# A two-layer decoder step on one core: the opening rearranged, from the token transposes to the first delta head

## The chip, the cores and the metric

The kernel runs on one core of a Trainium2 chip, in one launch. The metric is the device time of that core in microseconds (us): the median of three runs of the whole program.

## What is computed

One inference step of a two-layer decoder, for a prompt of 1024 tokens and 8 sampled sequences of 8 tokens, 1024 features wide, all in float32. Layer 0 is a gated DeltaNet mixer and an MLP, then come a shared K/V projection and, in layer 1, differential attention and a second MLP. The change lies in the beginning of layer 0's mixer. Cut to that:

```python
def delta_mixer(x, s0, conv_buf, w_in, conv_w, a_log, dt_bias, o_norm, w_out, chunk):
    proj = x @ w_in                                   # x: rmsnorm(hidden, ln_mix[0])
    qkv, conv_new = causal_conv(proj[..., :A_CONV_W], conv_buf, conv_w)
    qkv = jax.nn.silu(qkv)
    z = proj[..., A_CONV_W:A_CONV_W + A_V_W]
    b = proj[..., A_CONV_W + A_V_W:A_CONV_W + A_V_W + A_HEADS]
    a = proj[..., A_CONV_W + A_V_W + A_HEADS:]
    q = l2norm(qkv[..., :A_QK_W]) * (A_DK ** -0.5)    # per head
    k = l2norm(qkv[..., A_QK_W:2 * A_QK_W])
    beta = jax.nn.sigmoid(b)
    g = -jnp.exp(a_log) * jax.nn.softplus(a + dt_bias)
    o, s_fin = gated_delta_rule(q, k, v, g, beta, s0, chunk)
```

## The kernel before

**Layout.** Features lie on the partitions and tokens along the rows. The 1088 tokens come in as nine tiles of 128 (the last has 64), and as columns they fall into three groups of 364, 364 and 360. Every float32 product is made of three: each operand is split into a high part (`x_hi`, `w_hi`) and the rest (`x_lo`, `w_lo`), and `slab_products` (L203) sums high by high, low by high and high by low. A *slab* is 1024 input features by 128 output columns of a weight, 72 products in all (8 blocks of features `k`, 3 kinds, 3 token groups). Slab n uses slot n % 2 of two sets of buffers: SP loads it (`load_slab`, when slab n-2 has been split), GpSimd multiplies it by the norm's gain (`scale_slab`, L183), ScalarE writes `w_hi` (`hi_slab`, L189; when slab n-2 has been used), VectorE writes `w_lo` (`lo_slab`, L193).

**Order.** Nothing is scheduled by a planner: each engine has one queue, written out by hand in the functions `start_*`, `gates_*` and `delta_window_*`, and engines wait on semaphores (`Steps`).

**Opening.** `start_sync` issues the identity, four token tiles, 20 small constants and rows, and then tiles 4 to 8 as the four buffers `XIN` come free. `start_tensor` waits for all constants and transposes each tile into two PSUM banks (L307). For each tile ScalarE sums squares (L346), copies the banks to `x_hi` (L351) and VectorE takes `x_lo` (L384) and builds a diagonal matrix (L378), of which TensorE makes row sums (`sum_bcast`, L331). Then parameter rows, conv weights and the sampled conv state are transposed, and only then does SP issue the weights of the gates and the first slab (`gates_sync`).

**Gates.** `gates_tensor` runs the 72 products of a 128-column slab that holds `b` and `a` of all heads (L484), goes back to tokens by nine transposes (L491), and after a chain of small VectorE and ScalarE steps makes running sums and totals by 18 products of 8 columns (L496, L499; 36 instructions) and one more (L502).

**First window.** `delta_window_*(None, 0)` runs head 0's slabs q, k, v and z one after the other into PSUM banks 0 to 2. After each of q, k and v VectorE empties the banks into a conv input (`evacuate`, L1179 to L1189), runs four taps (`conv_tap`, L1155, L1157); ScalarE applies SiLU (L941, with table loads for SiLU and back, L336); `act_norm` squares (L929), TensorE sums (`pe_norm`, L698), ScalarE takes log and exponential, and `qk_normed` (L1196) scales q or k. Then `delta_pre_tensor` (L709, L719) begins head 0's delta rule, and the loop over heads follows.

## Time and profile before

| what | value |
|---|---|
| median of 3 runs | 3517.68 us (3509.05 to 3520.74) |
| span of the profiled execution, first to last instruction | 3506.3 us |
| time of the profiled execution outside its span | not recorded; the fastest of the three runs is 2.75 us above the span, the median 11.4 us |
| TensorE busy | 3292.3 us, 94% of the span |
| mean granted TensorE clock | 0.973 of full speed |
| delta rule of head 0 begins on TensorE | 140.03 us into the span |

The profile is one execution. Times count from the span's first instruction. TensorE is busy nearly all the time, so what an idle stretch of it costs is read in that stretch. A matmul row names the output and both inputs; "x18" counts instructions, and a plain float32 product shows as two.

### The profile page before, as it was taken

How to read it: one execution, taken by the hardware profiler on the slowest of the kernel's cores; microseconds unless marked ns; L12 is line 12 of the kernel's file. 1: busy time of each engine (PE TensorE's matmuls, PEld its weight loads, DVE VectorE, ACT ScalarE, POOL GpSimd, SP SyncE). 2: the span in 40 equal slices, each digit the busy share in tenths (PEclk: the TensorE clock that was granted, in tenths of full speed). 3: DMA queues.
4: the chain of work that ended last, by engine and by line, in shares of the span. 5: the costliest groups of instructions: out<-in, count | busy, mean ns of one | idle time of the engine just before them, and what ended most of it. 6: DMA issues, size and time to landing. Idle time of an engine off the chain costs nothing. (4 is left out here: it accounts for less than half of the span.)

```text
span 3506.3 us, 59936 instructions
## 1 busy us (share of the span) xinstructions
PE 3292.3 (94%) x23951; PEld 3147.2 (90%) x23951; DVE 1518.9 (43%) x2295; ACT 1131.2 (32%) x2096; POOL 611.6 (17%) x421
## 2 busy tenths in 40 slices
PE   5899889888979999999999999999989999999998
PEld 4888878887869999999999888888879999999998
DVE  2545555555537232222224555555557222322222
ACT  3444444445431211111113354444451311111111
POOL 0212221222112311222113000000002311122210
PEclk7999999999979999999999999999999999999999
DMA  2010101011001111111111222222211111111111
GB/s 88 20 38 21 38 26 33 26 33 32 27 20 42 43 43 49 49 43 43 49 43 37 84 64 63 68 60 59 60 32 43 48 43 43 49 49 43 43 48 64
DMA packets 255565, 157.90 MB, mean 45 GB/s; under 512 B 10016, under 2 KB 252082, under 8 KB 255282
## 3 DMA queue, kind: packets, MB, share of 16 engines
q1 hardware_dynamic: 255306, 154.08, 15.2%
q8 instruction: 208, 3.41, 0.4%
q14 instruction: 51, 0.42, 0.0%
HBM read 133.39 MB, written 18.42 MB: 43 GB/s over the span
## 5 line engine op out<-in xcount | busy, mean ns | idle before, releaser
L203 PE MATMUL ps<-x_hi,w_hi 128*128 128x364 f32 (+1 forms) x2304 | 544.3, 344 | 3.6 <-issue 2.6
L203 PE MATMUL ps<-x_lo,w_hi 128*128 128x364 f32 (+1 forms) x2304 | 508.6, 329 | 0.0
L203 PE MATMUL ps<-x_hi,w_lo 128*128 128x364 f32 (+1 forms) x2304 | 507.6, 329 | 0.0
L193 DVE TENSOR_TENSOR w_lo<-w_raw,w_hi 128x1024 fp32r<-128x1024 f32 x200 | 288.4, 1442 | 474.3 <-ACT w_hi L189 474.3
L189 ACT ACTIVATE w_hi<-w_raw 128x1024 fp32r<-128x1024 f32 x200 | 211.7, 1059 | 817.2 <-PE ps L203 593.4
L183 POOL TENSOR_TENSOR w_raw<-w_raw,params 128x1024 f32<-128x1024 f32 x120 | 235.6, 1964 | 1226.1 <-DMA w_raw<-in_w_in_a 451.8
L203 PEld LDWEIGHTS ps<-x_hi,w_hi 128*128 128x128 f32 x2304 | 395.9, 189 | 31.7 <-issue 12.3
L203 PEld LDWEIGHTS ps<-x_lo,w_hi 128*128 128x128 f32 x2304 | 400.2, 189 | 0.0
L203 PEld LDWEIGHTS ps<-x_hi,w_lo 128*128 128x128 f32 x2304 | 400.0, 189 | 0.0
L1636 DVE TENSOR_TENSOR acc<-ps,acc 128x1092 f32<-128x1092 f32 x128 | 165.6, 1294 | 435.4 <-PE ps L203 435.4
L203 PE MATMUL ps<-hidden_hi,w_hi 128*128 128x364 f32 (+1 forms) x1536 | 339.3, 329 | 0.0
L203 PE MATMUL ps<-hidden_hi,w_lo 128*128 128x364 f32 (+1 forms) x1536 | 338.4, 328 | 0.0
L203 PE MATMUL ps<-hidden_lo,w_hi 128*128 128x364 f32 (+1 forms) x1536 | 338.4, 328 | 0.0
L1656 POOL TENSOR_TENSOR hidden_lo<-tmp,hidden_hi 128x1092 fp32r<-128x1092 f32 x64 | 162.8, 2544 | 798.4 <-ACT hidden_hi L1605 798.4
L203 PEld LDWEIGHTS ps<-hidden_lo,w_hi 128*128 128x128 f32 x1536 | 266.4, 189 | 0.0
L203 PEld LDWEIGHTS ps<-hidden_hi,w_hi 128*128 128x128 f32 x1536 | 266.2, 188 | 0.0
L203 PEld LDWEIGHTS ps<-hidden_hi,w_lo 128*128 128x128 f32 x1536 | 266.1, 188 | 0.0
L1603 ACT ACTIVATE tmp<-tmp 128x1092 f32<-128x1092 f32 x64 | 71.6, 1118 | 416.0 <-DVE tmp L1625 416.0
L1625 DVE SCALAR_TENSOR_TENSOR tmp<-ps,rstd 128x1092 f32<-128x1092 f32 x64 | 82.9, 1295 | 243.2 <-PE ps L203 234.9
L1896 PE MATMUL ps<-x_hi,w_hi 128*128 128x364 f32 (+1 forms) x504 | 175.9, 349 | 3.7 <-DVE mix L2412 3.5
L1896 PE MATMUL ps<-x_hi,w_lo 128*128 128x364 f32 (+1 forms) x504 | 165.2, 328 | 0.0
L1896 PE MATMUL ps<-x_lo,w_hi 128*128 128x364 f32 (+1 forms) x504 | 165.0, 327 | 0.0
(365 smaller groups left out, 5121.5 us busy)
## 6 DMA issues: line engine op xcount, KB each, us to landing
w_raw<-in_w_up SPq DMA_DIRECT2D x64, 512.0 KB, 3.9
w_raw<-in_w_down SPq DMA_DIRECT2D x64, 512.0 KB, 3.4
w_raw<-in_w_in_a SPq DMA_DIRECT2D x32, 512.0 KB, 4.1
w_raw<-in_w_kv SPq DMA_DIRECT2D x16, 512.0 KB, 3.8
cache_pages<-in_cache_k SPq DMA_DIRECT2D x128, 64.0 KB, 1.9
cache_pages<-in_cache_v SPq DMA_DIRECT2D x128, 64.0 KB, 1.9
x_in<-in_x_prompt SPq DMA_DIRECT2D x8, 512.0 KB, 4.0
state_sample<-in_state_delta SPq DMA_DIRECT2D x8, 512.0 KB, 4.0
```

The source lines that it names most:

```text
L183: nc.gpsimd.tensor_tensor(RAW[s.slot][:, :, :], RAW[s.slot][:, :, :], gain(g).unsqueeze(2).to_broadcast([P, KC, P]), ALU.mult).then_inc(w_ ...
L189: nc.scalar.activation(WH[s.slot][:, :, :], RAW[s.slot][:, :, :], ACT.Copy).then_inc(w_hi.sem, 1)
L193: nc.vector.tensor_tensor(WL[s.slot][:, :, :], RAW[s.slot][:, :, :], WH[s.slot][:, :, :].bitcast(F32), ALU.subtract).then_inc(w_lo.sem, 1)
L203: mm = nc.tensor.matmul(PS[:, bank + g, 0:WIDTH[g]], wt, x[:, k, g * GRP:g * GRP + WIDTH[g]], start=(k == 0 and t == 0), stop=(k == chunks ...
L1603: nc.scalar.activation(t, t, ACT.Square).then_inc(self.hid.sem, 1)
L1625: nc.vector.scalar_tensor_tensor(grouped(TMP[up][:, :]), banks(3 * op), 0.0, grouped(RSTD[:, :]), ALU.max, ALU.mult).then_inc(self.free.se ...
L1636: nc.vector.tensor_tensor(grouped(ACC[:, m, :]), banks(3 * ((op + a) % 2)), grouped(ACC[:, m, :]), ALU.add).then_inc(self.free.sem, 1)
L1656: nc.gpsimd.tensor_tensor(HID[par][1][:, s, :], TMP[up][:, :], HID[par][0][:, s, :].bitcast(F32), ALU.subtract).then_inc(self.lo.sem, 1)
L1896: mm = nc.tensor.matmul(PS[:, bank, 0:WIDTH[g]], w[s.slot][:, k, :], x[:, k, g * GRP:g * GRP + WIDTH[g]], start=(k == 0 and t == 0), stop= ...
```

## The change

The tokens get nine buffers of their own, in the space of `MIX`, and SP issues them with head 0's q and k slabs between them; the constants, rows and the gates' weights follow. The gain of the first norm comes in its own small row, so that GpSimd can scale slab 0 early. TensorE transposes token tiles a half at a time into banks 6 and 7. Slab q's products of token group 0 go between the halves of tiles 3 to 5, slab k's between those of tiles 6 to 8 (`unit_products`, one bank for each slab and group: q in 0 to 2, k in 3 to 5). The other groups follow, with the small transposes between them. ScalarE's sums of squares are put behind the copies, and the row sums are products of a broadcast column with the identity instead of a diagonal matrix. The gates' products come after slab v and run into the z slab; the transposes back to tokens become nine products of 16 columns, the 18 small products four. `first_window_*` takes the place of `delta_window_*(None, 0)`. The loop over heads and all that follows are as before.

```diff
...
+        const(IDENT[:, :], np.eye(P, dtype=np.float32), "c_ident", g_in)
+        sp.dma_start(GROWS[:, :], ln_mix[0].rearrange("(k c) -> k c", c=P)).then_inc(g_in, 16)
+        token_tile(sp, 0)
+        in_load(sp, 0)
+        token_tile(sp, 1)
+        token_tile(sp, 2)
+        token_tile(sp, 3)
+        in_load(sp, 1)
+        for t in range(4, U):
+            token_tile(sp, t)
...
+        def group(s, g, ks):
+            if 0 in ks:
+                pe.wait_ge(w_lo.sem, w_lo.at(s.n))
+                pe.wait_ge(t_lo.sem, t_lo.at(2 * (3 * g + 2) + 1))
+            return unit_products(s, 3 * s.n + g, g, ks)
...
+        for t in range(3, 6):
+            tile_half(t, 0)
+            group(q, 0, (range(0, 1), range(3, 4), range(6, 7))[t - 3])
+            tile_half(t, 1)
+            group(q, 0, (range(1, 3), range(4, 6), range(7, 8))[t - 3])
...
+        group(q, 1, range(KC))
...
+        group(k, 1, range(KC))
...
+        group(q, 2, range(KC)).then_inc(w_used.sem, 1)
+        pe.wait_ge(n_ln.sem, n_ln.at(1))
+        pe.wait_ge(t_ss.sem, t_ss.at(U - 1))
+        token_sum(U - 1, 6, 0).then_inc(t_bc.sem, 1)
...
+        group(k, 2, range(KC)).then_inc(w_used.sem, 1)
...
+        return nc.tensor.matmul(PS[:, bank, x * P:x * P + w], SSC[0:w, t:t + 1].to_broadcast([w, P]), IDENT[0:w, 0:w],
+                                start=True, stop=True)
...
+    def first_window_tensor(pe):
+
+        v, z = in_slab(0, 2), in_slab(0, 3)
+        pe.wait_ge(w_lo.sem, w_lo.at(v.n))
+        pe.wait_ge(a_ev.sem, a_ev.at(0, 3))
+        slab_products(v, 0, XH, XL, range(KC), KC).then_inc(w_used.sem, 1)
+        for k in range(KC):
+            if 2 <= k < 5:
+                pe_norm(pe, q_pe, q_sq, q_ln, 0, k - 2)
+            gates_products(pe, k)
+        pe.wait_ge(w_lo.sem, w_lo.at(z.n))
+        for k in range(KC):
+            if k == 1:
+                gates_to_token(pe)
...
+            if k == 5:
+                gates_sums(pe)
...
+    def first_window_vector(dve):
+        lo_slab(dve, in_slab(0, 2))
...
+        evacuate(dve, 0, 0)
+        for w in range(TAPS):
+            conv_tap(dve, None, 0, 0, w)
+        evacuate(dve, 0, 1, base=3)
+        gates_weight_vector(dve)
+        for w in range(TAPS):
+            conv_tap(dve, None, 0, 1, w)
+        lo_slab(dve, in_slab(0, 3))
+        evacuate(dve, 0, 2)
+        for w in range(TAPS):
+            conv_tap(dve, None, 0, 2, w)
+        qk_normed(dve, 0, 0)
+        gates_vector(dve)
+        head_copies(dve, 0)
+        evacuate(dve, 0, 3)
+        qk_normed(dve, 0, 1)
...
```

TensorE's queue at the token tiles. Before, each tile (`x_in`) is transposed as a whole, with the row sums of the tile ahead behind it:

```order
L307 MATMUL ps<-ident,x_in_68 128x128 [waits x_lo_and_y_copied_by_vector,x_in3]
L307 MATMUL ps<-ident,x_in_68 128x128 x7
L331 MATMUL ps<-diag_76,ones 128x128 [waits x_diag]
L307 MATMUL ps<-ident,x_in_65 128x128 [waits x_lo_and_y_copied_by_vector,x_in0]
L307 MATMUL ps<-ident,x_in_65 128x128 x7
L331 MATMUL ps<-diag_77,ones 128x128 [waits x_diag]
```

Now, at the fourth tile (`x_in_100`) and the first half of the fifth:

```order
L374 MATMUL ps<-ident,x_in_100 128x128 [waits x_lo_and_y_copied_by_vector,x_in3]
L374 MATMUL ps<-ident,x_in_100 128x128 x3
L2035 MATMUL ps<-x_hi,w_hi_54 128x364 [waits x_lo_and_y_copied_by_vector,w_lo]
L2035 MATMUL ps<-x_lo,w_hi_54 128x364
L2035 MATMUL ps<-x_hi,w_lo_56 128x364
L374 MATMUL ps<-ident,x_in_100 128x128 [waits x_lo_and_y_copied_by_vector]
L374 MATMUL ps<-ident,x_in_100 128x128 x3
...
L374 MATMUL ps<-ident,x_in_101 128x128 [waits x_lo_and_y_copied_by_vector,x_in0]
```

The row sums have left this place, and products of slab q stand between the halves, the first of them behind a wait for `w_lo`.

ScalarE's queue from the first slab's split on, before (the gates' exponentials stand ahead of the SiLU of q):

```order
L507 ACTIVATE w_ba_hi<-w_ba_raw 128x1024 [waits gate_pool]
L510 ACTIVATE rstd<-ps 128x1024 [waits x_sum_bcast]
...
L941 ACT_TABLE_LOAD
L941 ACTIVATE q_t<-q_t 128x1088 [waits conv_taps]
L336 ACT_TABLE_LOAD
L189 ACTIVATE w_hi_55<-w_raw_53 128x1024 [waits w_used,w_scaled]
L929 ACTIVATE squares<-q_t 128x1092 [waits silu_done]
```

Now, from the v slab's split on:

```order
L189 ACTIVATE w_hi_54<-w_raw_52 128x1024 [waits w_used,w_scaled]
L1044 ACT_TABLE_LOAD
L1044 ACTIVATE q_t<-q_t 128x1088 [waits conv_taps]
L596 ACTIVATE w_ba_hi<-w_ba_raw 128x1024 [waits gate_pool]
L189 ACTIVATE w_hi_55<-w_raw_53 128x1024 [waits w_used,w_scaled]
L1044 ACTIVATE k_t<-k_t 128x1088 [waits conv_taps]
L432 ACT_TABLE_LOAD
L1032 ACTIVATE squares<-q_t 128x1092 [waits silu_done]
```

The squares of q, which TensorE's sums for q's norm wait for, now stand behind the SiLU of k, and that waits for k's four conv taps.

VectorE's queue at the end of the first window, now (`head_scalars_all` and `gate` are the gates' tables; before, all the gates' steps stood ahead of the q slab's evacuation):

```order
L656 TENSOR_SCALAR head_scalars_all<-head_scalars_all 128x8x9 [waits gate_scalar,gate_vector]
L657 MEMSET head_scalars_all 64x8 [waits gate_vector]
L658 MEMSET q_decayed 128x64
L1322 TENSOR_SCALAR sample_decay<-sample_decay_all 128x8 [waits gate_vector]
L1323 TENSOR_SCALAR head_scalars<-head_scalars_all 128x54
L1290 TENSOR_TENSOR z_silu<-ps,rstd 128x364 [waits w_used,o_gated]
L1290 TENSOR_TENSOR z_silu<-ps,rstd 128x364 x2
L1318 SCALAR_TENSOR_TENSOR k_t<-k_t,head_rstd 128x1092 [waits qk_rstd]
```

The z slab's evacuation stands behind a gates' step that waits for ScalarE.

## Rows read from the trace of the kernel before

**Rows 1.** The page of the profile: its first line.
```profile
span 3506.3 us, 59936 instructions
```

**Rows 2.** Busy time by stretch: stretch, us, each engine's busy us, clock, DMA share, GB/s.
```profile
core 0: us, PE busy (x) PEld busy (x) DVE busy (x) ACT busy (x) POOL busy (x), PEclk, DMA share, GB/s
0.00:13.25 13.25, 0.00 (x0) 0.00 (x1) 0.33 (x7) 2.43 (x3) 0.20 (x4) 1.00 0.69 233
...
0.00:52.40 52.40, 16.51 (x118) 14.62 (x118) 18.52 (x40) 24.72 (x47) 6.79 (x7) 0.83 0.46 143
52.40:82.70 30.30, 24.14 (x119) 23.58 (x120) 4.22 (x16) 1.04 (x5) 1.90 (x1) 0.73 0.02 5
82.70:139.30 56.60, 54.29 (x305) 51.41 (x304) 27.62 (x62) 18.70 (x25) 3.28 (x2) 0.97 0.11 29
```

**Rows 3.** Order of time, TensorE, 12 to 40: start, us, instructions [idle before <-releaser].
```profile
13.25 3.68 PE L307 MATMUL ps<-ident,x_in 128*128 128x128 f32 x16 [13.25 <-DMA batch_mask<-c_batch]
...
27.86 1.06 PE L307 MATMUL ps<-ident,x_in 128*128 128x128 f32 x8 [0.72 <-DVE x_lo L384]
...
34.14 2.55 PE L323 MATMUL ps<-ident,state_conv_rows 24*128 24x24 f32 x24
```

**Rows 4.** Order of time, TensorE, gates and first window.
```profile
52.44 1.27 PE L484 MATMUL ps<-x_hi,w_ba_hi 128*128 128x364 f32 x3 [15.75 <-DVE w_ba_lo L542]
...
58.66 0.66 PE L484 MATMUL ps<-x_lo,w_ba_hi 128*128 128x364 f32 x3
...
74.61 4.01 PE L496 MATMUL ps<-head_scalars_all,inc 128*128 128x8 f32 x18 [4.57 <-DVE head_scalars_all L566]
...
98.49 0.66 PE L203 MATMUL ps<-x_hi,w_hi 128*128 128x364 f32 x3
98.99 0.65 PE L203 MATMUL ps<-x_lo,w_hi 128*128 128x364 f32 x3
...
112.87 0.78 PE L698 MATMUL ps<-squares,ones 128*128 128x364 f32 x2
113.20 0.94 PE L203 MATMUL ps<-x_hi,w_hi 128*128 128x364 f32 x3
...
140.03 2.25 PE L709 MATMUL ps<-ident,head_scalars 128*128 128x128 f32 x18 [0.79 <-DVE z_silu L1168]
```

**Rows 5.** Order of time, ScalarE, the opening and the first window.
```profile
4.89 1.06 ACT L346 ACTIVATE sq_token<-x_in 128x1024 f32<-128x1024 f32 x1 [2.85 <-DMA x_in<-in_x_prompt]
...
46.65 1.06 ACT L189 ACTIVATE w_hi<-w_raw 128x1024 fp32r<-128x1024 f32 x1 [9.27 <-POOL w_raw L183]
...
104.55 1.12 ACT L941 ACTIVATE q_t<-q_t 128x1088 f32<-128x1088 f32 x1 [5.89 <-DVE q_t L1157]
105.68 1.28 ACT L336 ACT_TABLE_LOAD   x1
...
110.13 1.10 ACT L929 ACTIVATE squares<-q_t 128x1092 f32<-128x1092 f32 x1
...
144.14 0.98 ACT L954 ACTIVATE decay_beta_t<-decay_t,head_scalars 128x128 f32<-128x128 f32 x3
```

**Rows 6.** Order of time, VectorE, the first window.
```profile
85.51 1.23 DVE L193 TENSOR_TENSOR w_lo<-w_raw,w_hi 128x1024 fp32r<-128x1024 f32 x1
...
96.23 0.98 DVE L1179 TENSOR_TENSOR conv_in_prompt<-ps,rstd 128x364 f32<-128x364 f32 x2 [9.40 <-PE ps L203]
...
98.03 0.75 DVE L1155 TENSOR_SCALAR q_t<-conv_in_prompt,conv_w_head 128x1024 f32<-128x1024 f32 x1
...
104.43 0.17 DVE L1176 COPY conv_in_sample<-state_conv_t 128x24 f32<-128x24 f32 x1
...
139.34 1.42 DVE L1168 TENSOR_TENSOR z_silu<-ps,rstd 128x364 f32<-128x364 f32 x3 [8.03 <-PE ps L203]
140.68 1.28 DVE L1196 SCALAR_TENSOR_TENSOR k_t<-k_t,head_rstd 128x1092 f32<-128x1092 f32 x1
```

**Rows 7.** Order of time, GpSimd, 30 to 170: the first slab's scaling.
```profile
44.72 1.89 POOL L183 TENSOR_TENSOR w_raw<-w_raw,params 128x1024 f32<-128x1024 f32 x1 [44.26 <-DMA w_raw<-in_w_in_a]
```

More of the change, by code:

```diff
@@ new lines, in program @@
+    CWH = keep.tensor("conv_w_head", [P, TAPS, 3])
+    TAIL = keep.tensor("conv_tail", [P, 3, 27])
+    TAILT = keep.tensor("conv_tail_t", [27, 3, P])
+    g_in = nc.alloc_semaphore("ident_and_mix_gain_in")
+    c_in = nc.alloc_semaphore("constants_in")
+    r_in = nc.alloc_semaphore("rows_in")
+    x_in = [nc.alloc_semaphore(f"x_in{i}") for i in range(4)]
+    s_tr = Steps(nc, "start_transposed")
+    s_cp = Steps(nc, "start_copied")
+    t_tr = Steps(nc, "xy_transposed")
+    t_hi = Steps(nc, "x_hi_and_y_copied_by_scalar")
@@ L450, in program, with start_gpsimd @@
+    def start_gpsimd(pool):
+        pool.wait_ge(s_cp.sem, s_cp.at(0))
+        scale_slab(pool, Slab(0), G_MIX0)
+        scale_slab(pool, Slab(1), G_MIX0)
+        pool.wait_ge(gp, 80)
+        nc.gpsimd.tensor_tensor(WBR[:, :, :], WBR[:, :, :],
+                                gain(G_MIX0).unsqueeze(2).to_broadcast([P, KC, P]), ALU.mult).then_inc(g_pool.sem, 1)
+        scale_slab(pool, Slab(2), G_MIX0)
+        scale_slab(pool, Slab(3), G_MIX0)
     gp = nc.alloc_semaphore("gate_in")
@@ L493, in gates_tensor, with head_cols, gates_sums @@
         mm.then_inc(g_pe.sem, 1)
+    def head_cols(bank):
+        return PS[:, bank, 0:H * U].rearrange("p (h u) -> p h u", u=U)
+    def gates_sums(pe):
         pe.wait_ge(g_dve.sem, g_dve.at(10))
[L495 to L500 removed]
+        for bank, prompt, sample in ((4, INC[:, 0, :], INC[:, 3, :]), (5, ONES[:, :], BO8[:, :])):
+            nc.tensor.matmul(head_cols(bank)[:, :, 0:U - 1], prompt, HSA[:, :, 0, 0:U - 1], start=True, stop=True)
+            nc.tensor.matmul(head_cols(bank)[:, :, U - 1:U], sample, HSA[:, :, 0, U - 1:U], start=True, stop=True)
@@ L575, in gates_vector @@
         nc.vector.memset(HSA[NS:P, :, 0, U - 1:U], NEG)
-        for i in range(2):
-            nc.vector.memset(RP[i][:, 0:TAPS - 1], 0.0)
-        for i in range(3):
-            nc.vector.memset(QKV[i][:, T:UW], 0.0)
         step(nc.vector.memset(QD[:, T:UW], 0.0))
@@ L667, in delta_sync @@
         if g is not None:
-            for s in range(3):
+            for s in range(3) if h is not None else (2,):
                 load_slab(sp, in_slab(g, s), w_in_a[0, :, ds(s * D + g * P, P)].rearrange("(k p) c -> p k c", p=P))
@@ L1294, in delta_all_tensor @@
     def delta_all_tensor(pe):
[L1295 to L1296 removed]
+        first_window_tensor(pe)
         def body(h):
```

526 lines of the change are left out of this document (282 added, 244 removed).

## The prediction

> **What bounds the kernel now.** I read the page first: one core, span 3506.3 us [rows 1]. TensorE bounds nearly all of it, so a change to the opening is worth the TensorE idleness or slowness that it takes out before head 0's delta rule, at 140.03 us [rows 4]; what follows is unchanged code and moves as a block. Then busy time by stretch [rows 2]: of the first 52.40 us TensorE is busy 16.51; the gates, 52.40 to 82.70, run at a mean clock of 0.73; only the first window, 82.70 to 139.30, is dense (54.29 of 56.60). Then the order of time. Until 13.25 TensorE waits for the last constant [rows 3], though token 0 had landed when ScalarE began on it at 4.89 [rows 5]. Until 52.44 it waits for the gates' weights, which SP had issued late (15.75 us idle, [rows 4]), and a chain of small steps holds it again until 74.61. The reader is to see three holes, none filled by work that depends on what is waited for.
>
> **Unit prices.** At the full clock three products of 364 columns take 0.50 us (98.49 to 98.99, [rows 4]): 3.97 us for a slab's 24 products of one token group, 11.9 for a slab, 1.49 for one block `k`. The gates' first three, after an idle stretch, show 1.27 against 0.66 for those at 58.66: half speed, 1.2 for 2.4 GHz. Between the two rows lie 6.2 us, a loss of up to 3.1 for a start from idleness; I write 2.7 [rows 4]. A sum for a norm costs 0.33 (112.87 to 113.20), and the next three products last 0.94 instead of 0.66: 0.61 in all [rows 4].
>
> **The change, part by part, as the new path.**
>
> *Start to tile 3.* The wait for constants goes. Token 0 lands about 0.4 later than 4.89 [rows 5], for one more small issue ahead of it: 5.3. In the first 13.25 us 233 GB/s were moved, 3.1 MB [rows 2]; tokens 0 to 3 and slab 0 are 2.6 MB, there by some 12 us. Slab 0, second in line, is there at 7.5, scaled at 9.4 (1.89, [rows 7]), split high behind the four copies of tokens 0 and 1 (near 12.3; 1.06, [rows 5]), split low at 13.5 to 14 (1.23, [rows 6]). VectorE's `x_lo` of tile 2 stands behind that, and tile 3 needs its bank: **15.0**. Bounds: 13 (the DMAs come as fast as tokens alone) and 18.
>
> *Tiles 3 to 8 with 48 products.* Eight transposes 1.06 [rows 3]: six tiles 6.0 (the last is narrow), 48 products 7.9. 13.9, and 2.7 for the clock, since the first transposes of before took 3.68 for 16 [rows 3]. ScalarE has for each tile two copies and a sum of squares, about 2.3 us together, just under TensorE's 2.6, with the slab split between: I allow 1.4 for waits. **33.0.** Bounds: 30 (clock up by then) and 42 (half clock to the end).
>
> *The rest of q and k.* Four groups of 24 products, 15.9; 24 small transposes 2.55 [rows 3]; eight row sums at 0.25 (18 instructions are nine such products, 2.25 for L709, [rows 4]) 2.0; the other small ones 0.7: 21.2, **54.2**. The waits here (rows, conv weights, sums of squares) end earlier: five sums of squares after 33 take 6.7, until 40, ahead of their use near 42.
>
> *To slab v.* q's last product ends near 50.2. Then the last row sum, log and exponential of `rstd` (1.4), the split of slab v (1.06 and 1.23, [rows 5, 6]), the evacuation of q (96.23 to 98.03 less its tail copies, 1.6, [rows 6]): v starts at **56.0**, an idle time of 1.8 that did not exist before, since `first_window_tensor` waits for all three banks. SP, GpSimd: slabs 2 and 3 are issued behind the gates' weights, by 30, long before.
>
> *Slab v, gates' products.* 11.9, to 67.9; two blocks of the gates, 70.9. Now the first sum for q's norm waits for the squares of q. VectorE: taps of q 98.03 to 104.43 less one `w_lo`, 5.3 [rows 6], to 61.6; evacuation of k 1.8; split of the gates' weights, behind SiLU of q (1.12) and their high part (1.06), 65.1 with a memset; taps of k 5.3, 70.4. ScalarE: SiLU of k 1.12, table 1.28, squares 1.10 [rows 5]: 73.9, with hand-offs 74.4. TensorE stands **3.5 us** (bounds 2 and 5.5). After 4.57 us without work, the 8-column products from 74.61 ran in a stretch of mean clock 0.73 [rows 2, 4], so I charge a second 2.7. Behind the waiting product are the other six blocks, so z too. 74.4 + 8.9 + 3 x 0.61 + 2.7 = **87.8**.
>
> *Slab z with the gates' rest.* z 11.9; nine products of 16 columns, 18 instructions, at 4.01/18 = 0.22 slow or 0.11 fast [rows 4]: 2.0; tail transposes 0.25; five gate sums of ten instructions 1.2, where 37 instructions stood; three sums 1.85. 17.2, **105.0**. The gates' chain from transposed `b`, `a` to the sums was idle 4.57 plus the reads [rows 4]; here it has three blocks and the tail, 4.8, and one more block, 6.2, before TensorE asks: hidden, and if it were not, 1 us.
>
> *The end.* VectorE's z evacuation now stands behind a gates' step that waits for ScalarE's last five exponentials, and these stand behind k's log and exponential. Counted from the last norm sum (103.5): 0.5 + 1.1 + 0.9, then VectorE's copies 0.7: the evacuation starts at 106.7 instead of right after z. With 1.42 and 1.28 [rows 6] k is ready at **109.4**; before, at 141.96. ScalarE still has both SiLUs and two table loads, as before, where its first exponential of head 0 began at 144.14 [rows 5]; here at about 111.5, so it holds nothing longer.
>
> **Sum.** 141.96 - 109.4 = 32.6. Some twenty hand-offs on the path cost a few hundredths each that I have not listed: 31 us net. On the profiled execution that is 3506.3 to 3475.3. Its time outside the span isn't recorded; the runs go from 3509.05 to 3520.74, median 3517.68, so I take the difference from the median: **3486.7**. The bounds of the steps, set against each other, give gains of 24 to 37, and the median of three runs may sit 5.8 away (half the spread of before).
>
> **The rivals.**
>
> *The clock stays low while tokens are transposed.* For: the first 16 transposes took 3.68, 0.23 each, and the products between them are few. Against: from the third tile on eight took 1.06, with only a small sum between the tiles [rows 3]. If TensorE stayed at 1.2 GHz to the end of tile 8, the 13.9 us cost 11.4 more instead of 2.7, and group q 1 pays a start of 2.7: gain 31 - 11 = 20, 3497.7. The Trainium skill ("TensorE: Matmul & The Clock Gate", Part 4) says that transposes do not count as TensorE work for the clock gate; by that rule this rival holds, but the 1.06 of this trace speaks against it.
>
> *The gates' steps come out into the open.* The change moves a serial chain beside dense products; if q's squares and the last exponentials come 5 us later each than I work out (VectorE's queue is the one in which everything stands behind everything), the gain is 21 or less: 3497. Against: the VectorE rows are the same operations on the same shapes.
>
> *The change does not put tokens in flight as it says.* Tiles 4 to 8 still wait, in SP's queue, for tiles 0 to 3 to land; if these or the rows come late, TensorE stands after tile 3. At 233 GB/s [rows 2] 5.4 MB are there by 26 us, tile 8 is needed near 30. It would cost a few us, 3490.
>
> *Slower.* One mechanism: TensorE never gets back to 2.4 GHz between the many short waits. Everything from 15 us on, 78 us of work at full speed, would cost 0.8 times as much again, 62 less the 8 I already charge: 54 against 31, 3541. It decides from about 38 us of full-speed work done at the half clock. Against it: the dense gate products of before recovered within 6 us [rows 4], and here 33 to 68 us is dense but for one short wait.
>
> **How the numbers follow.** Forecast with its bounds 0.76 (SP's rival within it); low clock among the transposes 0.10; gates in the open 0.08; a mixture that leaves under 10.5 us (0.3%, about what a measurement of this kernel can tell from no change) 0.04; slower 0.02. The range for 8 in 10: gains of 24 to 37 give 3480.7 to 3493.7, with the run-to-run part 3474 to 3499, which takes in the first rival's middle. Faster 0.94, same 0.04, slower 0.02.
>
> **What would show it.** Right: transposes from 5.3; first slab products near 15 to 17; v near 56; a TensorE wait of 2 to 5 us for the squares of q near 71; L786, the old L709, near 107 instead of 140.03. Wrong: clock 0.5 from 15 to 33; a z evacuation more than 3 us after z; head 0's delta rule starting after 116.

## The result, and the profile after

The changed kernel takes 3482.28 us (median of 4 runs, 3475.50 to 3484.93) against 3514.45 for the kernel before (4 runs, 3509.05 to 3520.74): a ratio of 0.9913, 95% interval 0.9898 to 0.9928. The forecast was 3486.7 us, range 3474 to 3499, so the sign, the range and the size hold: 32.2 us gained, 31 forecast. Two of the forecast's parts do not hold, and they nearly cancel: the opening gained some 38 us (35 in one trace of three, where the clock fell), and some 6 were lost again in code that the change does not touch. That the sum came out within 1.2 us is luck.

The page's first line, answering [rows 1]; this execution took 3480.69 us, so 1.8 lie outside the span:

```profile
span 3478.9 us, 59870 instructions
```

Busy time by stretch, as [rows 2] (stretch, its length, each engine's busy time with instructions, granted clock, DMA share, GB/s):

```profile
0.00:15.00 15.00, 6.75 (x28) 5.44 (x29) 5.71 (x18) 5.99 (x9) 4.22 (x6) 1.00 0.87 310
15.00:31.42 16.42, 15.38 (x96) 13.96 (x94) 8.96 (x14) 11.51 (x21) 4.16 (x3) 1.00 0.74 214
31.42:53.23 21.81, 20.74 (x142) 19.83 (x143) 3.65 (x14) 11.54 (x21) 1.90 (x1) 1.00 0.00 1
53.23:68.38 15.15, 15.15 (x90) 14.85 (x90) 14.49 (x28) 3.72 (x4) 0.00 (x0) 1.00 0.01 2
68.38:71.27 2.89, 0.00 (x0) 0.00 (x0) 2.82 (x10) 2.81 (x3) 0.00 (x0) 1.00 0.00 0
71.27:82.14 10.87, 10.87 (x60) 10.17 (x61) 5.96 (x9) 2.54 (x4) 0.00 (x0) 1.00 0.00 0
82.14:102.16 20.02, 17.67 (x110) 16.39 (x110) 5.63 (x22) 7.22 (x18) 1.90 (x1) 1.00 0.20 55
```

The holes of before are gone. TensorE (the first busy figure) idles 8.3 of the first 15 us, then 2.1 in 38 us, 2.89 in one piece, and 2.35 at the end: 15.6 us in 102.16. In the stretches of before it idled 35.89 of 52.40, 6.16 of 30.30 and 2.31 of 56.60, 44.4 us in 139.3 [rows 2]. The rest of the gain is busy time: 94.9 us before, 86.6 after, over the same stretches; in before the gates ran at a mean clock of 0.73 there [rows 2].

In order of time, TensorE, answering [rows 3, 4] (start, busy us, instructions, in brackets the idle time before them and what ended it):

```profile
5.08 1.97 PE L374 MATMUL ps<-ident,x_in 128*128 128x128 f32 x8 [2.10 <-DMA x_in<-in_x_prompt]
...
15.14 0.65 PE L2035 MATMUL ps<-x_hi,w_hi 128*128 128x364 f32 x1
15.59 0.51 PE L2035 MATMUL ps<-x_lo,w_hi 128*128 128x364 f32 x1
...
19.44 0.33 PE L2035 MATMUL ps<-x_lo,w_hi 128*128 128x364 f32 x1
...
31.42 0.22 PE L399 MATMUL ps<-ident,param_rows 36*128 36x36 f32 x1 [0.32 <-DVE x_lo L510]
...
53.23 0.73 PE L203 MATMUL ps<-x_hi,w_hi 128*128 128x364 f32 x3 [1.08 <-DVE conv_in_sample L1305]
...
71.27 0.88 PE L775 MATMUL ps<-squares,ones 128*128 128x364 f32 x2 [2.89 <-ACT squares L1032]
...
83.69 2.18 PE L578 MATMUL ps<-ident,ba_features 128*128 128x16 f32 x18
...
102.16 2.24 PE L786 MATMUL ps<-ident,head_scalars 128*128 128x128 f32 x18 [2.35 <-DVE z_silu L1290]
```

VectorE at the end of the opening, where its last step on the gates stands behind ScalarE's exponentials, and then ScalarE's first exponential of head 0 (144.14 before, [rows 5]):

```profile
100.77 0.20 DVE L656 TENSOR_SCALAR head_scalars_all<-head_scalars_all 128x72 f32<-128x72 f32 x1 [6.73 <-ACT sample_decay_all L614]
...
101.48 1.42 DVE L1290 TENSOR_TENSOR z_silu<-ps,rstd 128x364 f32<-128x364 f32 x3
```
```profile
105.40 0.99 ACT L1057 ACTIVATE decay_beta_t<-decay_t,head_scalars 128x128 f32<-128x128 f32 x3
```

L786, the old L709, starts at 102.16 instead of 140.03: 37.9 us; the exponential comes 38.7 earlier. From there the program is the same. Yet the spans differ by 27.4 us. To see where 11 us went, I took the start of each of VectorE's 200 weight splits (`w_lo`, counted from 0) in both traces: the lead is 38.2 us at slab 5, 38.1 at slab 108 (the loop over heads, the projection and the first MLP between them), 29.8 at slab 132 (the attention) and 28.9 at the last. The experiments had to say whether that loss belongs to the change.

### The profile page after: what moved, and what is told of

Read it like the earlier page. It is cut to its first block and busy times, and to the rows that moved or that the text cites. A ratio compares the mean times of both kernels' runs of the same rounds, so it can differ in the third digit from the quotient of the medians.

```text
span 3478.9 us, 59870 instructions
## 1 busy us (share of the span) xinstructions
PE 3289.4 (95%) x23933; PEld 3144.7 (90%) x23933; DVE 1506.6 (43%) x2284; ACT 1131.0 (33%) x2096; POOL 614.5 (18%) x421
## 5 line engine op out<-in xcount | busy, mean ns | idle before, releaser
L203 PE MATMUL ps<-x_hi,w_hi 128*128 128x364 f32 x2262 | 530.9, 342 | 4.4 <-issue 2.3
L203 PE MATMUL ps<-x_lo,w_hi 128*128 128x364 f32 x2262 | 498.5, 328 | 0.7 <-issue 0.7
L203 PE MATMUL ps<-x_hi,w_lo 128*128 128x364 f32 x2262 | 495.9, 327 | 0.0
L203 PEld LDWEIGHTS ps<-x_hi,w_hi 128*128 128x128 f32 x2262 | 386.2, 188 | 30.5 <-issue 10.6
L203 PEld LDWEIGHTS ps<-x_lo,w_hi 128*128 128x128 f32 x2262 | 391.5, 188 | 1.3 <-issue 1.3
L203 PEld LDWEIGHTS ps<-x_hi,w_lo 128*128 128x128 f32 x2262 | 390.8, 188 | 0.0
L1795 POOL TENSOR_TENSOR hidden_lo<-tmp,hidden_hi 128x1092 fp32r<-128x1092 f32 x64 | 162.8, 2544 | 798.7 <-ACT hidden_hi L1744 798.7
L2035 PE MATMUL ps<-x_hi,w_hi 128*128 128x364 f32 (+1 forms) x552 | 193.7, 351 | 5.3 <-DVE mix L2551 5.1
L2035 PE MATMUL ps<-x_lo,w_hi 128*128 128x364 f32 (+1 forms) x552 | 181.3, 329 | 0.0
L2035 PE MATMUL ps<-x_hi,w_lo 128*128 128x364 f32 (+1 forms) x552 | 181.3, 328 | 0.0
```

Source lines behind the costliest of these rows:

```text
L203: mm = nc.tensor.matmul(PS[:, bank + g, 0:WIDTH[g]], wt, x[:, k, g * GRP:g * GRP + WIDTH[g]], start=(k == 0 and t == 0), stop=(k == chunks ...
L1795: nc.gpsimd.tensor_tensor(HID[par][1][:, s, :], TMP[up][:, :], HID[par][0][:, s, :].bitcast(F32), ALU.subtract).then_inc(self.lo.sem, 1)
L2035: mm = nc.tensor.matmul(PS[:, bank, 0:WIDTH[g]], w[s.slot][:, k, :], x[:, k, g * GRP:g * GRP + WIDTH[g]], start=(k == 0 and t == 0), stop= ...
```

## The experiments

All but the controls start from the changed kernel. Since whole runs of one kernel spread over 10 us and more, I read each edit first by its landmarks in the opening, then by its time.

### The same kernels again

No edit: before once more, and the changed kernel twice.

> The kernel of before once more, unchanged, as a control for the attention stage. In the profiled pair the lead of the changed kernel was about 38 us from the fifth weight slab that VectorE splits to the 108th, and 27 us at the end: of the 11 us given back, 8 lie between the 108th and the 132nd slab, where the attention of the heads stands (681.7 us before, 690.0 us after). Theory A, executions of one and the same code differ there by several us because the granted clock dips at other moments: this run's stretch differs from 681.7 us by 2 us or more. Rival B, the change itself lengthens the attention: this run gives 681.7 us within 2 us. The opening (to the first product of the first token tile's second stage at 140.0 us) should repeat within 1 us by either.

> The changed kernel once more, unchanged, timed in three rounds, as the other half of the control. Theory A (the attention stage varies by itself): the stretch from the 108th to the 132nd slab differs from 690.0 us by 2 us or more, or falls into the range of the two runs of before; the opening repeats within 1 us (first product behind the gates at 102.2 us, first exponential of head 0 at 105.4 us). Rival B (the change lengthens the attention): 690 us within 2 us, and the kernel of before stays near 681.7. The ratio should come out near 0.991 either way; a ratio by the opening alone would be 0.989 (38 of 3515 us).

> The changed kernel a third time, unchanged, beside the two runs below on one chip. Theory A (a kernel's time moves by up to some 10 us with the moments at which the clock dips, opening alike): the median falls between 3475 and 3488 us; the stretch of the attention (108th to 132nd slab, 690.0 and 680.5 us in the two traces so far) lies anywhere between 680 and 690 us; and the three norm sums behind the wait of 2.9 us on TensorE run either at full rate (gates done at 82.1 us) or at half (84.9), as the two traces so far show one of each. Rival B (the two traces differed by accident of one sort that does not repeat): the numbers are those of one of them within 0.5 us.

Measured: 3515.02 us (one run); 3481.59 (ratio 0.9919, 0.9897 to 0.9941); 3478.01 (0.9904, 0.9884 to 0.9924). The attention, slab 108 to 132, in before, before again, the changed kernel and its second trace (stretch, its length, TensorE's busy time, clock, DMA share, GB/s):

```profile
1981.86:2663.52 681.66, 655.31 (x4462) 0.96 0.21 56
```
```profile
1984.29:2668.62 684.33, 656.91 (x4462) 0.96 0.21 55
```
```profile
1943.73:2633.72 689.99, 661.24 (x4462) 0.95 0.20 55
```
```profile
1950.71:2631.21 680.50, 653.67 (x4462) 0.96 0.21 56
```

The changed kernel gives the longest and the shortest of the four, 683.4 in its third trace, and 680.5 to 690.5 over all traces of this study. The clock goes with it: in the second trace four slabs at clock 1.00 take 103.88 us, in the first the same four take 108.08 at 0.97. The 8 us given back in the attention are the scatter of this stage: before itself moved by 2.7 us between its two traces, the changed kernel by 9.5, and theory A holds on this stage in all three controls.

The second trace shows something else. TensorE's norm sums behind the wait for q's squares, where the first trace has the row at 71.27 shown above:

```profile
71.27 1.58 PE L775 MATMUL ps<-squares,ones 128*128 128x364 f32 x2 [2.90 <-ACT squares L1032]
...
75.37 1.42 PE L775 MATMUL ps<-squares,ones 128*128 128x364 f32 x2
```

The code and the wait are the same, but the second execution runs at half rate for some 6 us: the granted clock is 0.50 from 71 to 77 us there, 1.00 in the first. Z's first product, behind the gates', comes 2.8 us later (84.94 against 82.14), and so does all behind it; so the opening did not repeat within 1 us, as I had expected. Of the eight traces that hold this wait of 2.9 us, two show the fall, this one and that of the gates in the open below, where the half rate lasted some 4 us and cost 1.6.

### Squares of q earlier

```
+        act.wait_ge(a_si.sem, a_si.at(0))
+        nc.scalar.activation(SQ[:, :], QKV[0][:, 0:TP], ACT.Square).then_inc(q_sq.sem, 1)
...
-        act.wait_ge(a_si.sem, a_si.at(0))
-        act_norm(act, q_sq, q_pe, q_ln, 0, QKV[0][:, 0:TP], 1.0)
+        norm_log(act, q_pe, q_ln, 0, 1.0)
```

> The changed kernel with one edit: ScalarE squares q before it splits the z slab and takes the SiLU of k, in place of after both. It tests the term of the new wait: TensorE was idle for 2.9 us ahead of q's first norm sum, at 68.3 us. Theory 1 (the wait is the late squares and nothing else, and behind it TensorE runs without slack): the idle is gone, and every landmark on TensorE behind it, the end of the z products (99.8) and the first product behind the gates (102.2) among them, comes 2.5 to 3 us earlier; the first exponential of head 0 comes 2 to 3 us earlier than 105.4. Rival 2 (another chain ends just as late): the idle shrinks, but the z slab's split on ScalarE is now late, or the chain of exponentials and logs on ScalarE ends at its old time, and the landmarks behind move by less than 1 us. The whole run moves by 0 to -3 us, which the attention's own spread may hide.

```profile
68.16 0.78 PE L775 MATMUL ps<-squares,ones 128*128 128x364 f32 x2
```

The row has no bracket: the wait is gone. Z's first product comes at 78.99 where it came at 82.14, 3.2 us earlier. The products of z then fell to half rate at 83.8 for some 3 us, without any wait before them, and from z's first product to the one behind the gates (L786) it took 21.6 us in place of 20.0. So the first exponential of head 0 came at 103.80, 1.6 earlier, or 3.1 with that fall taken off. Theory 1 holds: the wait is the late squares alone, and TensorE's path has no slack behind it. The run took 3477.34 us (0.9898, 0.9877 to 0.9919), not told apart from the changed kernel by time alone.

### The gates' rest in the open

```
+        gates_to_token(pe)
+        gates_sums(pe)
         for k in range(KC):
-            if k == 1:
-                gates_to_token(pe)
...
-            if k == 5:
-                gates_sums(pe)
```

> The changed kernel with the gates' tail put in the open: the products that turn the gates by token and the sums of decays stand ahead of all products of z, in place of between them. It undoes the cover that the prediction named for these. In the changed kernel the turn takes 2.18 us of TensorE at 83.69 us and the sums 1.06 us at 92.2 us, with no idle ahead of either. Theory 1 (the z products hide the chain of VectorE and ScalarE between them): TensorE is now idle for the length of that chain, 6 to 10 us, the first product behind the gates comes that much later than 102.2 us, and the run is 6 to 10 us slower than the changed kernel. Rival 2 (VectorE's and ScalarE's work on the gates sets the first exponential of head 0 anyway, whatever TensorE does): TensorE's landmark moves, the first exponential by less than 3 us. If the granted clock falls in the new idle, some us more.

```profile
84.70 3.07 PE L578 MATMUL ps<-ident,ba_features 128*128 128x16 f32 x18 [1.48 <-DVE ba_features L632]
91.78 0.69 PE L588 MATMUL ps<-head_scalars_all,inc 128*128 128x64 f32 x2 [4.01 <-DVE head_scalars_all L649]
...
113.38 2.25 PE L786 MATMUL ps<-ident,head_scalars 128*128 128x128 f32 x18 [2.35 <-DVE z_silu L1288]
```

The chain between z's products costs 5.5 us of idleness in the open, and the clock fell in it (0.50 from 86 to 98 us) and behind the wait for the squares too. L786 comes 11.2 us later than 102.16, 8.4 later than in the trace that also paid the first fall. Theory 1 holds on the landmarks, and rival 2 does not, for the first exponential moves by as much; but the idleness is just under the 6 us that theory 1 named, and the half rate adds the rest. The cover that the forecast named is real. The run took 3486.53 us (0.9921, 0.9900 to 0.9943), 5 above the changed kernel beside it and so under the 6 to 10 of theory 1, and the two intervals overlap.

### The two halves of the change apart

First without the products between the transposes, then without the freedom of the loads:

```
-        for t in range(3, 6):
+        for t in range(3, U):
             tile_half(t, 0)
-            group(q, 0, (range(0, 1), range(3, 4), range(6, 7))[t - 3])
             tile_half(t, 1)
...
+        group(q, 0, range(KC))
+        group(k, 0, range(KC))
```

> The changed kernel with one part undone: no product of q's and k's first slabs stands between the transposes of token tiles 3 to 7; both slabs stand whole behind the last transpose. In the changed kernel the products begin at 15.1 us and the last group ends at 31.5 us; 16 us of TensorE hold 15.3 of work. Theory 1 (the products between the transposes fill TensorE while the split tokens of the next tile are still being made): TensorE is idle between the tiles, the last product of k's first slab ends 3 to 6 us later than 31.5, everything behind moves with it, the first exponential of head 0 comes 3 to 6 us later than in the two runs of the changed kernel (105.4 and 108.2). Rival 2 (the pace is set by ScalarE's and VectorE's splits and the groups only move): the last product ends within 1.5 us of 31.5. Besides, if the clock rises later because the transposes come with longer pauses, another 2 to 3 us are lost.

```profile
24.89 1.94 PE L374 MATMUL ps<-ident,x_in 128*128 128x128 f32 x8 [0.65 <-DVE x_lo L505]
...
28.86 0.67 PE L2030 MATMUL ps<-x_hi,w_hi 128*128 128x364 f32 x1
29.33 0.51 PE L2030 MATMUL ps<-x_lo,w_hi 128*128 128x364 f32 x1
```

TensorE in this stretch (stretch, its length, busy time, clock, DMA share, GB/s):

```profile
15.00:28.86 13.86, 10.16 (x46) 1.00 0.76 215
```

All transposes stay at half rate, 1.94 for eight up to the last full tile, though the wait between most tiles is only 0.65, and the products behind them begin at half rate too. V's first product comes at 60.80 in place of 53.23, 7.6 us later, and L786's counterpart at 109.71: theory 1, with its extra for the clock. 3490.34 us (0.9935, 0.9918 to 0.9952), by time alone not told apart from the changed kernel. The products between the transposes are thus worth 7.6 us, by two effects: they fill the waits, and the rate comes up with them. TensorE idles 3.7 us in the row above, 1.0 in the changed kernel's from 15.00 to 31.42; so my estimate is some 2.7 us for the waits and the larger rest, 4.9, for the rate. Theory 1 had it the other way round.

```
+            sp.wait_ge(t_tr.sem, t_tr.at(2 * (t - 4) + 1))
```

> The changed kernel with the other part undone: the load of token tile t (4 and above) is issued only when the transposes of tile t-4 are done, as if only four token buffers were there. In the changed kernel these tiles are issued between 5.1 and 11.7 us and are transposed from 14.4 us on. Theory 1 (with the products between the transposes, a tile is wanted only every 3.3 us, so the holding is hidden): the transposes of the last tile and the end of the groups move by 0 to 1.5 us from 31.5 us. Rival 2 (own buffers are what makes the opening short): the load of tile 4 is issued at about 7 us, the next ones as the transposes end, the landing takes 4 to 8 us from there, tiles 5 to 7 come late, the groups end 4 to 8 us later than 31.5 us, and so does all behind them.

SP's waits until 30 us in the changed kernel, and until 40 with the hold (engine and line, what it waited for, us in total, times, longest):

```profile
SPq L324 <- DMA x_in<-in_x_prompt: 5.0, 5, 2.4
```
```profile
SPq L324 <- PE ps L375: 13.1, 5, 3.5
```

SP now stands 13.1 us for TensorE, and nothing is lost: the transpose of the parameter rows, the next after the tokens', starts at 30.98 (31.42 in the changed kernel), v at 52.80 (53.23). 3476.20 us (0.9905, 0.9885 to 0.9925). The last five tiles were issued 1.8 to 5.9 us later than in the changed kernel (the last at 20.03 in place of 14.09) and still landed 4.5 us or more before their transposes. Theory 1: having all tokens in flight bought nothing that four buffers would not have given, in this order of loads, in which constants no longer stand ahead of the tokens.

### More work at the start

```
+        def spin(n):
+            for _ in range(n):
+                nc.tensor.matmul(PS[:, 1, 0:P], IDENT[:, :], IDENT[:, :], start=True, stop=True)
+
+        spin(4)
         for t in range(3):
             tile_half(t, 0)
             tile_half(t, 1)
+            spin((3, 2, 2)[t])
```

> The changed kernel with eleven more products of the identity with itself, four ahead of the first token tile's transposes and three, two and two behind the transposes of the first three tiles; they write a place in PSUM that nothing reads, so this adds work and no result. In the changed kernel the first 28 transposes and the first products ran at half rate until 18.6 us. Theory 1 (what holds the rate down is how little TensorE did before, so some more work lifts it earlier): the transposes of tiles 1 to 3 or the first products show full rate (0.166 us a product in place of 0.30) before 18.6 us, and the groups end 1 to 3 us earlier than 31.5. Rival 2 (the splits of the tokens set the pace until there, or the products come too short to lift the rate): the groups end within 0.7 us of 31.5 us, or up to 1 us later by the added work.

```profile
5.18 1.97 PE L374 MATMUL ps<-ident,x_in 128*128 128x128 f32 x8 [0.22 <-DMA x_in<-in_x_prompt]
6.94 1.49 PE L386 MATMUL ps<-ident 128*128 128x128 f32 x6
8.73 1.10 PE L374 MATMUL ps<-ident,x_in 128*128 128x128 f32 x8 [0.30 <-DMA x_in<-in_x_prompt]
...
14.31 0.33 PE L2041 MATMUL ps<-x_lo,w_hi 128*128 128x364 f32 x1
```

The second tile's transposes already run at full rate, and the first slab products take 0.166 us each at 14.3, where they took 0.30 until 18.6. The transposes end 2.8 us earlier (28.65), and the first exponential of head 0 comes at 102.60 in place of 105.40: theory 1, at its upper end. But the run took 3467.31 us (3466.71 to 3468.50; 0.9871, 0.9854 to 0.9887), some 14 us less than the changed kernel, which was timed on other occasions (12 to 17 by the ratios to before). The landmarks explain 3 of them. So I ran it again:

> The kernel with the eleven products of the identity once more, unchanged. Its four times lay between 3466.7 and 3468.5 us, 14 below the changed kernel's median, while its landmarks at the end of the opening were 2.8 us earlier (first exponential of head 0 at 102.6 us against 105.4). Theory A (2.8 us are the edit's, 5.6 against an execution that pays the half-rate sums; the rest is the moments of the dips, which do not belong to the edit): the median comes out between 3470 and 3483 us this time, with a spread of several us. Rival B (the earlier opening, or its other phase, spares dips later on in a repeatable way): the median is 3464 to 3470 us again, and the trace shows the same lead of about 41 us at the 108th and 39 us at the 132nd slab.

3468.67 us (3463.79 to 3476.25; 0.9882, 0.9860 to 0.9904), with leads of 44.6 us at slab 108 and 42.3 at 132. The changed kernel beside it took 3478.01, 9.3 us more. The median falls into rival B's range and just outside A's, and the leads are 3 us above those that B named: something more is saved, and in a repeatable way.

### Where the rest came from: a pause in each round of a loop

I looked for places where these traces gain on the changed kernel each time. They gain at slabs 8, 12, 16, 20, 24 and 28, at one place in each round of the loop over the middle heads. TensorE at slab 8, first in the kernel before, then in the changed one:

```profile
288.02 0.57 PE L766 MATMUL ps<-inverse_pair,level_t 64*64 64x64 f32 x12
288.39 0.31 PE L788 MATMUL ps<-half_product,inverse_pair 64*64 64x64 f32 x4
288.51 0.31 PE L791 MATMUL ps<-inverse_pair,half_product 64*64 64x64 f32 x4
289.48 0.27 PE L788 MATMUL ps<-half_product,inverse_pair 64*64 64x64 f32 x3 [0.65 <-issue]
```
```profile
248.99 0.56 PE L843 MATMUL ps<-inverse_pair,level_t 64*64 64x64 f32 x12
...
249.94 0.31 PE L868 MATMUL ps<-inverse_pair,half_product 64*64 64x64 f32 x4
251.72 0.45 PE L843 MATMUL ps<-inverse_pair,level_t 64*64 64x64 f32 x8 [1.47 <-DVE inverse_pair L1241]
```

In the same code TensorE pauses here once, but 8 instructions behind the twelve of `level_t` before, and 24 behind them after. The bracket of after names VectorE, which cannot be it: that VectorE step ended at 251.17 and TensorE resumed 0.55 later; in other rounds the same place shows "issue" (TensorE waited for nothing that the profile shows), 0.85 to 2.02 us; and in the run told next TensorE begins the same eight products before that VectorE step starts:

```profile
249.22 0.22 PE L843 MATMUL ps<-inverse_pair,level_t 64*64 64x64 f32 x1
```
```profile
249.53 0.56 DVE L1244 TENSOR_TENSOR inverse_pair<-ps,inverse_pair 128x384 f32<-128x384 f32 x1
```

Over the six rounds the pauses add up to 1.3 and 1.1 us in the two traces of before, 7.2 to 9.9 in the eight traces of kernels with the changed opening and no added products, and 0.4 to 1.4 in the three with the eleven (the last of them is told below), where the pause stands 2 instructions behind the twelve, 22 earlier. The eleven products are 22 instructions. One more run tells whether it is the number of instructions or the early warmth:

```
         for k in range(KC):
+            if k == 2:
+                for _ in range(11):
+                    nc.tensor.matmul(PS[:, 7, 0:P], IDENT[:, :], IDENT[:, :], start=True, stop=True)
             if 2 <= k < 5:
                 pe_norm(pe, q_pe, q_sq, q_ln, 0, k - 2)
```

> The changed kernel with eleven products of the identity on TensorE again, but not at the start: they stand directly ahead of q's first norm sum, in the wait of 2.9 us at 68 us, where TensorE has nothing else to do. What it tells apart: in the loop over the heads TensorE pauses once in each round at a fixed place of its instructions, 1.2 to 2.0 us long in all seven traces of the changed opening without added products (at the 8th, 12th ... 28th slab), 0 to 0.7 us in the traces of before and of the three kernels with the eleven products, in which the pause stands 22 instructions earlier; the eleven products are 22 instructions. Theory 1 (the place of the pause follows from how many instructions TensorE has ahead of the loop, and its price from which instruction it falls on): here the opening is that of the changed kernel (first product behind the gates at 101.7 to 102.2 us, or up to 2.8 later where the clock falls; first exponential of head 0 at 104.9 to 105.4 or as much later), but the pauses at these slabs are 0 to 0.7 us again, at the place they have with the early products, and the run comes to 3470 to 3476 us, 5 to 8 below the changed kernel. Rival 2 (the early products shorten the later run through the earlier opening or its other phase): the pauses are 1.2 to 2.0 us and the run is 3477 to 3484 us.

The opening, and then slab 8:

```profile
67.74 2.62 PE L1001 MATMUL ps<-ident 128*128 128x128 f32 x22
70.80 0.88 PE L775 MATMUL ps<-squares,ones 128*128 128x364 f32 x2 [0.43 <-ACT squares L1035]
```
```profile
247.73 0.56 PE L843 MATMUL ps<-inverse_pair,level_t 64*64 64x64 f32 x12
248.10 0.28 PE L865 MATMUL ps<-half_product,inverse_pair 64*64 64x64 f32 x2
248.58 0.27 PE L865 MATMUL ps<-half_product,inverse_pair 64*64 64x64 f32 x1 [0.21 <-issue]
```

The opening is the changed kernel's (first exponential at 104.91), the pause stands 2 behind the twelve, and the six rounds hold 0.21 us of pauses in all. From slab 5 to 33 the trace takes 869.7 us; the eight without added products take 872.3 to 877.4, mean 874.5, before 871.7 and 872.5, and the four with them 870.2 in the mean. Theory 1 holds on the place and the price (its text counts seven traces without added products and 1.2 to 2.0 us a pause; the rows show eight, and 0.58 to 2.02). On the whole run it does not decide: 3474.51 us lies in the range that theory 1 named, but the kernel before took 3505.91 beside it, and the ratio, 0.9901 (0.9883 to 0.9919), overlaps that of the changed kernel.

This is not the only place. Between slabs 5 and 33 other gaps of TensorE are marked "issue" too, in every trace, and they move as well: in sum 13.6 and 12.5 us in before, 7.3 to 7.6 in the three traces of the changed kernel, 9.2 to 11.0 in the four with the eleven products. So the changed opening lost 7.4 us at the place shown (8.6 against 1.2 in the mean) and won back 5.6 at the others.

What TensorE waits for shows in the DMA queues, though no releaser names it. The queue that carries instructions moved one packet in 0.3 us at 248.80 in the changed kernel (queue, packets, MB, share), and one at 246.00 here:

```profile
q8 instruction: 1, 0.02, 23.5%
```
```profile
q8 instruction: 1, 0.02, 19.2%
```

With windows of 0.1 us, that packet begins at 248.9, 481.8 and 597.1 us in the changed kernel, at slabs 8, 16 and 20, and TensorE resumes 2.7 to 2.9 us later each time, at 251.72, 484.57 and 599.96. In before it begins 2.4 to 2.5 us ahead of a resumption, here 2.6. So I read the pause as TensorE waiting for its next piece of program; that is a reading, for the trace does not say which engine the packet is for, and no run moved the packet alone. The Trainium skill ("Runtime: NRT & Kernel Launch", Instruction fetch mechanics) says that an engine's instructions are fetched in blocks, and that a taken branch to a block not held makes it wait for the fetch. A pause that comes back in each round of a loop, at a place that moves with the number of instructions ahead, agrees. The same section says that crossing a block's edge is mostly hidden; if the reading is right, it was not hidden at this place in the changed kernel, at 1.2 to 1.7 us a round, and nearly so in the others.

### All that helped, together, and one step of it alone

ScalarE's last five gate exponentials between k's squares and k's logarithms, with q's squares early as in the run above; then this with the eleven products at the start.

```
-        act_norm(act, q_sq, q_pe, q_ln, 1, QKV[1][:, 0:TP], 1.0)
+        nc.scalar.activation(SQ[:, :], QKV[1][:, 0:TP], ACT.Square).then_inc(q_sq.sem, 1)
         gates_last_scalar(act)
+        norm_log(act, q_pe, q_ln, 1, 1.0)
```

> The changed kernel with the squares of q ahead of the z slab's split on ScalarE, as in the run that moved them alone (there the wait of 2.9 us was gone), and besides with ScalarE's last five gate exponentials put between k's squares and k's logs, so that VectorE's last step on the gates, which waited 6.7 us for them, and the evacuation of z behind it come earlier. Theory 1: that wait on VectorE shrinks by 1.5 us or more, and the first product behind the gates comes 1 to 2 us earlier than with the squares alone (100.6 us, or 99.4 without that run's dip of the clock); the first exponential of head 0, for which ScalarE has the same list of work to do, comes up to 1 us earlier than 103.8. Rival 2: the gate exponentials cost another load of a function table on ScalarE (1.28 us each in the trace), and the first exponential of head 0 comes later than 103.8. Whole run: 2 to 4 us below the changed kernel, about 0.988 of before, which the attention's spread of several us makes hard to see in single runs.

> All that helped, together: the eleven products of the identity at the start (groups end at 28.7 in place of 31.4 us), the squares of q earlier on ScalarE (no wait of 2.9 us) and ScalarE's gate exponentials ahead of k's logs (VectorE's wait shorter). Theory 1 (the three lie one behind the other on the path and add up): first product behind the gates at 95.5 to 97 us, first exponential of head 0 at 98.5 to 100.5 us against 105.4 to 108.2 for the changed kernel, and the whole run 5 to 8 us below the changed kernel's. Rival 2 (they share what they win, since ScalarE's list of work ends late anyway): first exponential of head 0 not before 101.5 us.

```profile
98.40 2.25 PE L786 MATMUL ps<-ident,head_scalars 128*128 128x128 f32 x18 [0.79 <-DVE z_silu L1295]
```
```profile
94.68 2.25 PE L792 MATMUL ps<-ident,head_scalars 128*128 128x128 f32 x18 [0.79 <-DVE z_silu L1301]
```
```profile
98.80 0.98 ACT L1066 ACTIVATE decay_beta_t<-decay_t,head_scalars 128x128 f32<-128x128 f32 x3
```

The first of these rows is of the kernel without the eleven products, the other two are of the kernel with all. Without the eleven products VectorE's wait for the exponentials falls from 6.73 to 0.95 us, TensorE's last wait from 2.35 to 0.79, L786's counterpart starts at 98.40 and the first exponential at 102.52: theory 1. The run took 3473.98 us (0.9888, 0.9871 to 0.9904). Together, L786's counterpart starts at 94.68, 7.5 us earlier than 102.16, and the first exponential at 98.80, 6.6 earlier: theory 1, the three lie one behind the other (94.68 is even 0.8 us earlier than it named). The run took **3460.65 us** (3453.96 to 3465.91), a ratio of 0.9850 (0.9828 to 0.9872), 17 us below the changed kernel beside it (3478.01). That is more than the 5 to 8 that I had expected, which left out the loop: in the two traces 6.4 us are won by slab 5, and 7.5 more between slabs 5 and 33. It beats both kernels.

## Why the prediction was right, point by point

| landmark, us | forecast | measured |
|---|---|---|
| tile 3 | 15.0 | 14.40 |
| end of the transposes and the products between them | 33.0 | 31.4 |
| slab v starts | 56.0 | 53.23 |
| TensorE stands for q's squares | 3.5 | 2.89 |
| end of the gates' products | 87.8 | 82.14 (84.94 where the clock fell) |
| evacuation of z | 106.7 | 101.48 |
| L786 | near 107 | 102.16 (104.94) |
| first exponential of head 0 | 111.5 | 105.40 (108.18) |

*Tokens to slab v.* Right in its order and its reasons, too dear by 2.8 us: the transposes end 1.6 early (of the forecast's 56.0 for v, half a microsecond stands in none of its terms: 50.2 and the steps behind it add up to 55.5), and from there to v it takes 21.8 us, not 23.0. The idle time before v is 1.08, not 1.8, and the 24 small transposes take 1.65, not 2.55 [rows 3].

*The wait for q's squares.* Found in the right place, for the right reason and near the right length. The 2.7 us for the clock behind it is the term that was mis-sized in most executions: with the same code it was 0 in six traces of eight, 2.8 in one and 1.6 in one. I put it into the sum as certain.

*Gates in the open.* This rival asked for q's squares and the last exponentials 5 us later than worked out; both came earlier (71.27 against 74.4, and the evacuation behind the exponentials at 101.48 against 106.7). That the cover matters is shown: with it removed L786 comes 8.4 to 11.2 us later, and with it the chain costs nothing (no bracket at 83.69).

*The clock stays low among the transposes.* It did until 18.6 us, and without products between them it stays low up to the last tile. My argument against it, eight in 1.06 us [rows 3], was of a different stretch: those transposes followed sixteen that ran without a gap, and what came between them was a product. The first eight at full rate in before:

```profile
17.81 1.07 PE L307 MATMUL ps<-ident,x_in 128*128 128x128 f32 x8 [0.46 <-DVE x_lo L384]
```

The rival failed because of the slab's products, which I had not set against it. Its price was also off: 13.9 us of work at half the rate take 13.9 more, not 11.4, and where the clock did stay low, with the products taken out from between the transposes, v came 7.6 us later. The rule of the Trainium skill ("TensorE: Matmul & The Clock Gate", Part 4) that I cited there agrees with that run (1.94 us up to the last full tile) better than my objection did.

*Tokens in flight.* I had said that a late tile would cost a few us; the hold shows that they can be issued up to 5.9 us later and still land 4.5 us or more ahead of their use.

*What follows moves as a block.* This is the step that failed. I put it down as unchanged code, and it is, but it is not at an unchanged place. In means over the two traces of before and the three of the changed kernel, slab 5 comes 38.1 us earlier; from 5 to 33 (the loop over the heads) 2.9 are lost, from 33 to 108 0.2, in the attention 1.7, from 132 to the last slab 1.1, behind it 0.2: 32 us are left. The 2.9 go with the pauses: at the place shown they cost 7.4 us more than in before, at the other places 5.6 less, net 1.8. That the pause at the place shown moves and shrinks with the number of instructions ahead is shown by the eleven products placed late; what remains of the 2.9, about 1 us, is within the scatter of the stretch (872.7 to 877.4 in the three traces). Why before loses more at the other places was not tried. The 1.1 us repeats (798.7 to 799.5 where the pause is short, 799.8 to 800.9 where it is long), in a loop too, and probably has the same cause; that was not tried by itself. The 1.7 us are less than the scatter of that stage, and no cause is claimed.

*What the runs did not take apart.* Of the opening's 38 us, the runs undo the products between the transposes (7.6) and the cover of the gates' chain (8.4 to 11.2). That the wait for the constants and the 15.75 us for the gates' weights [rows 4] are gone is read from the two traces; no run put either back.

So 31 us net came out because the opening was under-estimated by 4 to 7 and the loss of some 6 behind it was not seen: the path through the opening was right, and the agreement of the sum was luck.

## What to carry to other kernels

Between transposes and short waits, put products that are due anyway: here that was worth 7.6 us, more of it by the higher rate than by the filled waits, while the buffers that let all loads fly were worth nothing. Code that is not edited still moves: in a kernel with loops, compare the same instruction of each round in both traces before charging a loss to the stage, and try a few needless instructions ahead of the loop: they moved a pause here, though the whole run with them alone (3474.51 us) was not told apart by time. Where whole runs scatter by 10 us, judge an edit of 3 us by its landmarks.

## What the runs showed of the hardware that I had not expected

- Behind the same wait of 2.9 us TensorE fell to half rate for some 4 to 6 us in two traces of eight and kept its rate in six, and a stretch without any wait fell too (83.8 us, squares earlier).
- The clock column reads 1.00 in the first 31 us, where transposes and products ran at half rate (0.25 against 0.13 us a transpose, 0.30 against 0.166 a product): at the start the rate is read from durations, not from that column.
- Without products between them, eight transposes kept taking 1.94 us until 26.8 us, with gaps of 0.65 to 1.5 us between the tiles; in before eight took 1.07 from 17.81 us on, behind sixteen without a gap [rows 3] and one product.
- A pause of TensorE at one place in each round of a loop, 0.58 to 2.02 us long in the changed opening and 0 to 0.52 with 22 more instructions ahead, followed instructions that stood 180 us earlier in time.
